# A two-branch decoder layer on eight cores: operand waits split, GpSimd's taps put ahead of its casts, the conditioning loads issued from ScalarE

## The chip, the cores and the metric

The kernel runs on all 8 NeuronCores of one Trainium2 chip. Each core computes one sequence of the batch of 8 by itself; no core talks to another. Two groups of four cores (0 to 3, 4 to 7) each share a die. The metric is device time in microseconds of the slowest core, from launch to end.

## The reference

For each sequence, x is 4096 x 1024 in float32. The layer is:

```
mod = c @ w_ada + b_ada;  shift, scale, gate = split(mod, 3)
h = rmsnorm(x, g_pre) * (1 + scale) + shift
p = h @ w_in                      # 8 blocks of 1024 columns: value, glu, za, u, v, zb, ga, gb
A: a = value * sigmoid(glu); y = causal depthwise conv of width 31; y = silu(layernorm(y)) * silu(za); y @ w_conv_out
B: u = gelu(u); v = layernorm(gelu(v)); s = tril(W_s) v + b_s inside chunks of 128 positions, per head
   (u * s * silu(zb)) @ w_sgu_out
merged = sigmoid(ga) * yA + sigmoid(gb) * yB
x = x + gate * (merged @ w_o);  out = rmsnorm(x, g_final)
```

So TensorE has eleven 1024 x 1024 projections of 4096 positions to do, beside the convolution, the position mixing and the transposes.

## The kernel before, in words

The 4096 positions are worked on in NT = 8 tiles of 512, in three passes over all tiles, after a head. TensorE's unit of work is a job: eight matmuls (kc = 0 to 7, 128 rows of the contraction each) that add up in one PSUM bank of 128 x 512. `channels()` makes a job whose output rows are channels (line 313), `tokens()` one whose output rows are positions (line 319). `bank_jobs()` lists all jobs of the kernel in TensorE's order; job n uses bank n modulo 7, and `begin()` waits until the reader of job n - 7 has freed that bank. Every engine runs its own program in its own order, and semaphores tie them: `pe_job` counts finished jobs, `d_...` are VectorE's (DVE) counters, `a_...` ScalarE's (ACT), `p_...` GpSimd's (POOL), `l_...` landings of DMAs (16 for each).

**Head.** SyncE's queue (SP) loads constants (`cst`, `cols`), the first tile of x in four pieces (`x_load(0)`), eight pieces of 1 MB of `w_ada` (the columns of shift and scale), and then the first four column blocks of `w_in` in eight pieces of 1 MB, one for each kc, in float32. Those pieces have four buffers (`w32`), so piece kc waits from the fifth on until DVE and POOL have cast piece kc - 4 to bf16 (`d_w`, `p_w`). TensorE multiplies c with each `w_ada` piece as it lands (line 494); between piece 4 and piece 5 it makes the first five transposes of x (line 339). DVE turns the sums into the columns `a_col` and `shift_col` (lines 767 to 777) and only then starts its casts (line 783). ACT writes h transposed from the eight transposes (line 557). `head()` then holds seven banks open and adds one kc after another as h and the weights come (line 355).

**Pass 1, `glu(i)`:** value and glu blocks, and the transposes of later tiles between them (`turn_jobs`). DVE multiplies value with the sigmoid (line 834) and has the row statistics and the normalization of later tiles of x between them (lines 730 to 751, `row_steps`). In tile 3, after column group j = 1, two jobs "wsb" multiply a matrix of ones with the masked W_s, and DVE combines their sums with b_s into `Cb` in eight instructions (line 849); they stand after j = 3 in DVE's program. Results go to DRAM as `a_d`.

**Pass 2, `mix(i)`:** jobs zb, v, u, the position mixing s, gb and yb, and the convolution of the finished `a_d`, eight jobs "cv" a tile. For cv(g) the tile `zum` must have landed (`a_load`, semaphore `l_ap`), and POOL must have made the tap table of g: `taps(g)` (line 1083) spreads the taps of g over 768 columns; there are NSLOT = 5 slots, and taps(g) waits from the sixth on for cv(g - 5). The slots lie where weights of pass 1 were, so the first five wait for the last job of pass 1. POOL also issues the DMAs that load weights and cast them on the way (`arrive`, line 1067), and computes the power -1/2 for each row statistic (line 1073). DVE finishes us[:, j, :] = u * s * silu(zb) in `uf(j)` (lines 955, 962, semaphore `d_uf`), and job yb(i, 0) needs all eight j as its eight kc.

**Pass 3:** jobs za, o, ga and ya. ya(i, 0) needs all eight products of DVE's `gate_conv` (`d_yz`), and the output job o(i, 0) all eight merged rows `msC` (`d_ms`). The o jobs of tile i are made between the za jobs of tile i + 1; only those of the last tile follow ya at once. DVE adds them to x (line 1021), ACT squares (line 670), DVE and POOL make the norm, DVE scales in two halves a row block (line 1012, `d_out`), and SP stores each row block of 128 x 1024 (line 1219).

Of the kernel before, what the change touches and what calls it, by code (L numbers as in the profile page):

```python
# [10 lines left out]
D = 1024  # L11
S = 4096
T = 512
NT = S // T
# [77 lines left out]
def build_nc():  # L92
# [3 lines left out]
    wada_d = dt_in("w_ada", [D, 3 * D])  # L96
# [206 lines left out]
    with nc.Block() as block:  # L303
        @block.tensor
        def _(pe):
# [4 lines left out]
                    pe.wait_ge(s, val)  # L310
                return banks[n % NRING]

            def channels(bank, w, lc, src):
                for kc in range(8):
                    last = pe.matmul(bank[:, :], w[:, kc, lc * 128:(lc + 1) * 128], src[:, kc, :],  # L315
                                     start=(kc == 0), stop=(kc == 7))
                last.then_inc(pe_job, 1)

            def tokens(bank, src, c, w):
                for kc in range(8):  # L320
                    last = pe.matmul(bank[:, :], src[:, kc, c * 128:(c + 1) * 128], w[:, kc, :],  # L321
                                     start=(kc == 0), stop=(kc == 7))
                last.then_inc(pe_job, 1)
# [68 lines left out]
            def mix(i):  # L392
# [56 lines left out]
                for j in range(8):  # L449
                    if j + 4 < 8:  # L450
                        channels(begin("gb", i, j + 4), slot(11), j, h)
                    if j == 0:
                        pe.wait_ge(d_uf, 8 * i + 8)
                    channels(begin("yb", i, j), slot(12 + j // 4), j % 4, us)

            def conv(g):
                b = g // 8
# [60 lines left out]
            def out_job(i, n):  # L518
                if n == 0:
                    if i == 0:  # L520
                        pe.wait_ge(l_wo[0], 16)
                        pe.wait_ge(l_wo[1], 16)
                    pe.wait_ge(d_ms, 8 * i + 8)
                tokens(begin("o", i, n // 2, n % 2), msC, n // 2, wo[n % 2])

            for i in range(NT):
                pe.wait_ge(l_h[i % 2], 16 * (i // 2 + 1))
                for n in range(8):
                    channels(begin("za", i, n), piece_of("win", 4 + n // 4, i), n % 4, hTc[i % 2])
                    if i > 0 and n >= 2:  # L530
                        out_job(i - 1, n - 2)
                if i > 0:
                    out_job(i - 1, 6)
                    out_job(i - 1, 7)
                ga_job(i, 0)
                ga_job(i, 1)
                for j in range(8):
                    if j + 2 < 8:
                        ga_job(i, j + 2)
                    w = piece_of("wco", j // 4, i)  # L540
                    if j == 0:
                        pe.wait_ge(d_yz, 8 * i + 8)
                    channels(begin("ya", i, j), w, j % 4, yn[i % 2])
            for n in range(8):
                out_job(NT - 1, n)

# [1 line left out]
        def _(act):  # L548
# [11 lines left out]
            def sg_free(kind, i, j):  # L560
# [3 lines left out]
                elif (kind, i) != ("gg", 0):  # L564
                    k0, i0 = sg_groups[sg_groups.index((kind, i)) - 1]
                    act.wait_ge(sg_reader[k0], 8 * i0 + j + 5)

            act.wait_ge(d_init, 1)
            act.activation(out=sg[0][:, 0:1], in_=neghalf[:, 0:1], func=AF.Sigmoid)
            act.wait_ge(d_ada, 2)  # L570
# [142 lines left out]
        def _(dve):  # L713
# [113 lines left out]
            def glu(i):  # L827
                aTi = aTile(i)
                for j in range(8):
# [8 lines left out]
                    if i == 2 and j == 5:  # L838
# [1 line left out]
                        dve.tensor_tensor(out=wsTm[:, :, :], in0=v32[0].rearrange("p (h t) -> p h t", h=8),  # L840
                                          in1=maskT.unsqueeze(1).to_broadcast([128, 8, 128]),
                                          op=ALU.mult).then_inc(d_ws, 1)
                    if i == 3 and j == 3:
                        dve.wait_ge(l_bs, 16)
                        for half in range(2):
                            bank = job("wsb", half)
                            for hh in range(4):
                                h = half * 4 + hh
                                dve.scalar_tensor_tensor(
                                    out=Cb[:, h, :], in0=bank[:, hh * 128:(hh + 1) * 128], scalar=col(C_SLB, h),  # L850
                                    in1=v32[1][:, h * 128:(h + 1) * 128],
                                    op0=ALU.mult, op1=ALU.add).then_inc(d_cb, 1)
# [211 lines left out]
        def _(pool):  # L1064
# [30 lines left out]
            for q in range(1, NT):  # L1095
# [11 lines left out]
                if q == 6:  # L1107
                    pool.wait_ge(pe_job, at[("tr", NT - 2, 7)] + 1)
                    pool.dma_start(out=cwp, in_=cwp_d).then_inc(l_cwp, 16)
            for k in range(2):  # L1110
                pool.wait_ge(l_ap[k], 16)
            arrive(11, 12, 13)
            pool.wait_ge(l_cwp, 16)
            pool.wait_ge(pe_job, at[("gv", NT - 1, 7)] + 1)
            for g in range(NSLOT):
                taps(g)
            for i in range(NT):
                if i == 0:
                    for g in range(NSLOT, 8):
# [16 lines left out]
        def _(sp):  # L1136
# [75 lines left out]
            def xf_load(i, c):  # L1212
                if i > 0:
                    sp.wait_ge(l_st[c], 16 * i)
                sp.dma_start(out=xrow[c], in_=xs_d[i, c * 128:(c + 1) * 128, :]).then_inc(l_xf[c], 16)

            def store(i, c):
                sp.wait_ge(d_out, 8 * i + 2 * c + 2)
                sp.dma_start(out=outs_d[i, c * 128:(c + 1) * 128, :], in_=xrow[c]).then_inc(l_st[c], 16)
# [1 line left out]
            sp.dma_start(out=cst.ap(), in_=cst_d).then_inc(l_const, 16)  # L1221
            sp.dma_start(out=cols.ap(), in_=cols_d).then_inc(l_const, 16)
            x_load(0)
            for kc in range(8):
                sp.dma_start(out=ada_st[kc], in_=wada_d[kc * 128:(kc + 1) * 128, 0:2 * D]).then_inc(l_ada[kc], 16)  # L1225
            for kc in range(8):
                if kc >= 4:
                    sp.wait_ge(d_w, 2 * (kc - 4) + 2)
# [74 lines left out]
            for i in range(NT):  # L1303
# [5 lines left out]
                if i + 1 < NT:  # L1309
# [3 lines left out]
                        m_load(i + 2)  # L1313
                    if i + 2 < NT:
                        y_load(i + 2)
            for c in range(4):
                store(NT - 1, c)
            for c in range(4):
                sp.wait_ge(l_st[c], 16 * NT)
    return nc  # L1320


# [58 lines left out]
```

## Time and profile before

| | us |
|---|---|
| three timed runs | 1568.82, 1415.31, 1416.22 |
| median | 1416.22 |
| the profiled execution | 1430.19 |
| its longest span, first to last instruction (core 3) | 1428.6 |
| its shortest span (core 6) | 1402.1 |
| TensorE busy on core 3 | 1366.0 (96%) |
| DVE, ACT, POOL busy on core 3 | 780.1, 475.7, 207.6 |

The profile shows one execution, on the core that took longest. Against its span of 1428.6 us the execution took 1430.19, so 1.6 us lie outside the instructions. TensorE is busy nearly throughout, so only the time in which it stands still, or runs at a lower clock, can be had back. A stall counts only with the wait that ends it last. The cores of this execution fall in two sets: 0, 1, 6 and 7 have spans of 1402 to 1405 us and a mean granted clock of 0.99; 2 to 5 have 1424 to 1429 us and 0.97. The profile's line of the granted clock shows where.

### The profile page before, as it was taken

The numbers are of one execution on the slowest core, as the hardware profiler recorded it, in microseconds if no ns is written. First come the engines' busy times: TensorE is split into PE (matmuls) and PEld (weight loads), VectorE is DVE, ScalarE is ACT, GpSimd is POOL, SyncE is SP. The second block draws the span as 40 slices with busy tenths as digits, with TensorE's granted clock in tenths as the row PEclk, the third lists the DMA queues.
The fourth block names the chain that finished last, engine by engine and source line by source line (L and its number), as shares of the span: only waits on it lengthen the run. The fifth ranks groups of instructions, "written<-read, shape, count | busy, mean of one in ns | idle before, by whom it ended". The sixth has DMA issues, their size and how long they took to land.

```text
span 1428.6 us, 20968 instructions; the slowest of 8 cores (1402.1 to 1428.6 us)
## 1 busy us (share of the span) xinstructions
PE 1366.0 (96%) x6863; PEld 649.9 (45%) x6863; DVE 780.1 (55%) x1421; ACT 475.7 (33%) x794; POOL 207.6 (15%) x198
## 2 busy tenths in 40 slices
PE   2799999998999999999999999999999999999997
PEld 0345455544444454545444454544444444444443
DVE  3374544414636447474656657465665665655744
ACT  0233233323223242333324242424434334334432
POOL 1321111104212022121212012110000000000000
PEclk9899999998888899999999999999999999999999
DMA  9979867749142292746634351396344454454431
GB/s 290 306 209 203 184 147 157 144 126 152 44 97 45 37 139 41 125 74 102 105 78 101 71 137 38 104 294 171 80 143 150 138 155 119 159 166 104 148 118 60
DMA packets 217402, 187.79 MB, mean 131 GB/s; under 512 B 137488, under 2 KB 189008, under 8 KB 211024
## 3 DMA queue, kind: packets, MB, share of 16 engines
q1 hardware_dynamic: 195904, 161.80, 41.9%
q0 software_dynamic: 16784, 18.35, 10.6%
q10 hardware_dynamic: 4608, 6.29, 1.6%
q8 instruction: 58, 0.95, 0.3%
q14 instruction: 48, 0.39, 0.1%
HBM read 152.31 MB, written 58.75 MB: 148 GB/s over the span
## 4 chain that ended last, share of the span: by engine, by line
PE 86%; DVE 5%; DMA 4%; issue 2%; SPq 1%; POOL 1%; DVEq 0%; ACT 0%; POOLq 0%; ACTq 0%
PE ps L315 64%; PE ps L321 8%; PE ps L330 7%; DMA sb_hT<-w_in 3%; PE ps L468 3%; PE ps L339 2%; DVE sb_t L955 2%; DVE sb_us L950 1%; DMA sb_W<-a_d 1%; SPq L1225 1%; PE ps L427 1%; PE ps L480 1%; DVE sb_us L962 0%; DVE sb_small L730 0%; DVE sb_small L731 0%
## 5 line engine op out<-in xcount | busy, mean ns | idle before, releaser
L315 PE MATMUL ps<-sb_hT,sb_W 128*128 128x512 bf16 x3008 | 702.2, 386 | 1.1 <-DVE sb_t L955 0.7
L315 PEld LDWEIGHTS ps<-sb_hT,sb_W 128*128 128x128 bf16 x3008 | 295.6, 99 | 336.6 <-issue 45.9
L1073 POOL TENSOR_TENSOR sb_small<-sb_small,sb_neghalf 128x1 f32<-128x1 f32 x96 | 72.9, 759 | 838.9 <-DVE sb_small L1005 453.7
L1083 POOL TENSOR_TENSOR sb_W<-sb_E,sb_xs 128x768 bf16<-128x768 bf16 x64 | 100.1, 1585 | 263.8 <-PE ps L468 263.8
L315 PE MATMUL ps<-sb_us,sb_W 128*128 128x512 bf16 x512 | 121.8, 393 | 4.7 <-DVE sb_us L962 4.7
L330 PE MATMUL ps<-sb_W,sb_t 128*128 128x512 bf16 x512 | 120.7, 393 | 0.8 <-DVE sb_t L907 0.7
L315 PE MATMUL ps<-sb_W 128*128 128x512 bf16 x512 | 118.3, 379 | 0.0
L315 PE MATMUL ps<-sb_aT,sb_W 128*128 128x512 bf16 x512 | 117.4, 379 | 0.0
L864 DVE TENSOR_SCALAR sb_aT<-ps,sb_cols 128x256 bf16<-128x256 f32 x128 | 55.4, 478 | 81.7 <-PE ps L468 81.0
L983 DVE SCALAR_TENSOR_TENSOR sb_ms<-ps,sb_sg 128x512 bf16<-128x512 f32 x56 | 38.4, 690 | 97.6 <-PE ps L315 97.6
L315 PEld LDWEIGHTS ps<-sb_us,sb_W 128*128 128x128 bf16 x512 | 51.1, 101 | 70.9 <-issue 26.8
L583 ACT ACTIVATE sb_sg<-ps 128x512 bf16<-128x512 f32 x64 | 37.9, 598 | 134.4 <-PE ps L315 117.8
L330 PEld LDWEIGHTS ps<-sb_W,sb_t 128*128 128x128 bf16 x512 | 50.7, 101 | 64.6 <-issue 19.0
L315 PEld LDWEIGHTS ps<-sb_W 128*128 128x128 bf16 x512 | 50.1, 98 | 60.4
L315 PEld LDWEIGHTS ps<-sb_aT,sb_W 128*128 128x128 bf16 x512 | 50.1, 98 | 60.5
L557 ACT ACTIVATE sb_hT<-ps,sb_shift_col,sb_a_col 128x512 bf16<-128x512 f32 x64 | 45.9, 775 | 85.3 <-PE ps L339 44.1
L633 ACT ACTIVATE sb_sg<-ps 128x512 bf16<-128x512 f32 x56 | 33.4, 597 | 119.2 <-DVE sb_ms L983 97.2
L661 ACT ACTIVATE sb_W<-sb_xs,sb_cols 128x512 bf16<-128x512 f32 x64 | 58.3, 922 | 42.9 <-DVE sb_xs L898 42.8
L1037 DVE TENSOR_TENSOR sb_W<-sb_W 128x512 bf16<-128x512 bf16 x64 | 27.2, 426 | 75.6 <-ACT sb_W L685 74.5
L628 ACT ACTIVATE sb_sg<-ps 128x512 bf16<-128x512 f32 x64 | 38.2, 597 | 87.0 <-PE ps L315 85.7
L321 PE MATMUL ps<-sb_W,sb_us 128*128 128x512 bf16 x256 | 60.5, 379 | 1.6 <-DVE sb_us L1056 1.6
L950 DVE TENSOR_TENSOR sb_us<-sb_us,sb_sg 128x512 bf16<-128x512 bf16 x64 | 60.5, 972 | 1.6 <-ACT sb_sg L628 1.3
(124 smaller groups left out, 1348.8 us busy)
## 6 DMA issues: line engine op xcount, KB each, us to landing
sb_xs<-x SPq DMA_DIRECT2D x16, 512.0 KB, 12.6
sb_W<-w_ada SPq DMA_DIRECT2D x8, 1024.0 KB, 23.6
hT_d<-sb_hT SPq DMA_DIRECT2D x8, 1024.0 KB, 8.3
sb_W<-w_in POOLq DMA_DIRECT2D x8, 1024.0 KB, 18.0
sb_hT<-hT_d SPq DMA_DIRECT2D x64, 128.0 KB, 5.4
y_d<-sb_aT SPq DMA_DIRECT2D x16, 512.0 KB, 4.3
mb_d<-sb_ms SPq DMA_DIRECT2D x64, 128.0 KB, 2.9
sb_W<-y_d SPq DMA_DIRECT2D x8, 1024.0 KB, 15.3
```

The costliest lines, as they stand in the source:

```text
L315: last = pe.matmul(bank[:, :], w[:, kc, lc * 128:(lc + 1) * 128], src[:, kc, :], start=(kc == 0), stop=(kc == 7))
L321: last = pe.matmul(bank[:, :], src[:, kc, c * 128:(c + 1) * 128], w[:, kc, :], start=(kc == 0), stop=(kc == 7))
L330: last = pe.matmul(bank[:, :], hv[c % 2][:, kc, :], slot(8 + half)[:, kc, :], start=(kc == 0), stop=(kc == 7))
L468: last = pe.matmul(bank[:, h * MP:(h + 1) * MP], w[:, k * 128:(k + 1) * 128], zum[b % 2][:, 2 * (g % 8) + h, 2 - q:2 - q + MP], start=(q = ...
L557: act.activation(out=hT[i % 2][:, kc, :], in_=bank[:, :], func=AF.Identity, bias=shift_col[:, kc:kc + 1], scale=a_col[:, kc:kc + 1]).then_ ...
L628: act.activation(out=sg[j % 4], in_=bank[:, :], func=AF.Gelu).then_inc(a_u, 1)
L661: act.activation(out=yn[i % 2][:, j, :].rearrange("q (m h) -> q m h", h=2), in_=strip_order(t32b[j % 2]), func=AF.Silu, bias=col(C_CLB, j) ...
L864: last = dve.tensor_scalar(out=yr[:, g % 8, sl], in0=bank[:, sl], scalar1=cols[:, 64 + 2 * g + h:65 + 2 * g + h], scalar2=None, op0=ALU.add)
L950: dve.tensor_tensor(out=us[:, j, :], in0=us[:, j, :], in1=sg[j % 4], op=ALU.mult).then_inc(d_uz, 1)
L983: dve.scalar_tensor_tensor(out=msA[:, j, :], in0=bank[:, :], scalar=2.0, in1=sg[j % 4], op0=ALU.mult, op1=ALU.mult).then_inc(d_mb, 1)
L1073: pool.tensor_tensor(out=rstd1[k][:, :], in0=tmp1[k][:, :], in1=neghalf[:, 0:1], op=ALU.pow).then_inc(p_pow, 1)
L1083: pool.tensor_tensor(out=o, in0=E8.ap().unsqueeze(1).unsqueeze(3).to_broadcast([128, 2 * NQ, 8, NP]), in1=cwp6[:, g, :, :].unsqueeze(2).to ...
```

## The change

It has six parts. (1) `channels()` and `tokens()` can take a semaphore and a base, and then wait ahead of each of the eight matmuls for one operand more. The first yb job and the first ya job of each tile and the first o job of each tile use it in place of one wait for all eight. (2) POOL makes the first five tap tables ahead of the waits for `l_ap` and the three weight DMAs. (3) DVE combines the mask sums after j = 1 of tile 3 in place of j = 3. (4) The eight `w_ada` loads are issued from ACT's queue as its first instructions. (5) SP waits for the fifth `w_ada` piece ahead of its first `w_in` piece. (6) The last two row blocks are stored in two halves each.

```diff
-            def channels(bank, w, lc, src):
+            def channels(bank, w, lc, src, ready=None):
                 for kc in range(8):
+                    if ready is not None:
+                        pe.wait_ge(ready[0], ready[1] + kc + 1)
                     last = pe.matmul(bank[:, :], w[:, kc, lc * 128:(lc + 1) * 128], src[:, kc, :],
                                      start=(kc == 0), stop=(kc == 7))
...
-                    if j == 0:
-                        pe.wait_ge(d_uf, 8 * i + 8)
-                    channels(begin("yb", i, j), slot(12 + j // 4), j % 4, us)
+                    channels(begin("yb", i, j), slot(12 + j // 4), j % 4, us, (d_uf, 8 * i) if j == 0 else None)
...
-                    pe.wait_ge(d_ms, 8 * i + 8)
-                tokens(begin("o", i, n // 2, n % 2), msC, n // 2, wo[n % 2])
+                tokens(begin("o", i, n // 2, n % 2), msC, n // 2, wo[n % 2], (d_ms, 8 * i) if n == 0 else None)
...
-                    if j == 0:
-                        pe.wait_ge(d_yz, 8 * i + 8)
-                    channels(begin("ya", i, j), w, j % 4, yn[i % 2])
+                    channels(begin("ya", i, j), w, j % 4, yn[i % 2], (d_yz, 8 * i) if j == 0 else None)
...
+            for kc in range(8):
+                act.dma_start(out=ada_st[kc], in_=wada_d[kc * 128:(kc + 1) * 128, 0:2 * D]).then_inc(l_ada[kc], 16)
             act.wait_ge(d_init, 1)
...
-                    if i == 3 and j == 3:
+                    if i == 3 and j == 1:
                         dve.wait_ge(l_bs, 16)
...
-            for k in range(2):
-                pool.wait_ge(l_ap[k], 16)
-            arrive(11, 12, 13)
             pool.wait_ge(l_cwp, 16)
             pool.wait_ge(pe_job, at[("gv", NT - 1, 7)] + 1)
             for g in range(NSLOT):
                 taps(g)
+            for k in range(2):
+                pool.wait_ge(l_ap[k], 16)
+            arrive(11, 12, 13)
...
+            def store_half(c, half):
+                sp.wait_ge(d_out, 8 * (NT - 1) + 2 * c + half + 1)
+                sl = slice(half * 512, (half + 1) * 512)
+                sp.dma_start(out=outs_d[NT - 1, c * 128:(c + 1) * 128, sl], in_=xrow[c][:, sl]).then_inc(l_st[c], 16)
...
             x_load(0)
-            for kc in range(8):
-                sp.dma_start(out=ada_st[kc], in_=wada_d[kc * 128:(kc + 1) * 128, 0:2 * D]).then_inc(l_ada[kc], 16)
+            sp.wait_ge(l_ada[4], 16)
...
-            for c in range(4):
-                store(NT - 1, c)
+            for c in range(2):
+                store(NT - 1, c)
+            for c in range(2, 4):
+                store_half(c, 0)
+                store_half(c, 1)
```

GpSimd's program between pass 1 and pass 2, before. `sb_W<-w_in` and `sb_W<-w_sgu_out` are the casting weight DMAs, `sb_W<-sb_E,sb_xs` the tap tables.

```order
L1067 DMA sb_W<-w_in 128x8x512 [waits s_l_ap0,s_l_ap1]
L1067 DMA sb_W<-w_sgu_out 128x8x512 x2
L1083 TENSOR_TENSOR sb_W<-sb_E,sb_xs 128x768 [waits s_l_cwp,s_pe_job]
L1083 TENSOR_TENSOR sb_W<-sb_E,sb_xs 128x768 x4
L1083 TENSOR_TENSOR sb_W<-sb_E,sb_xs 128x768 [waits s_pe_job] x3
```

The same place in the changed program:

```order
L1084 TENSOR_TENSOR sb_W<-sb_E,sb_xs 128x768 [waits s_l_cwp,s_pe_job]
L1084 TENSOR_TENSOR sb_W<-sb_E,sb_xs 128x768 x4
L1068 DMA sb_W<-w_in 128x8x512 [waits s_l_ap0,s_l_ap1]
L1068 DMA sb_W<-w_sgu_out 128x8x512 x2
L1084 TENSOR_TENSOR sb_W<-sb_E,sb_xs 128x768 [waits s_pe_job] x3
```

Five tables moved ahead of the wait for the loaded convolution input; the last three stayed behind the DMAs.

VectorE's program in tile 3 of pass 1, before (j = 1 begins at the first row; `sb_xs<-sb_xs,sb_small` normalizes a row block of x, `sb_ms<-ps,sb_sg` is the product of value and sigmoid):

```order
L834 TENSOR_TENSOR sb_ms<-ps,sb_sg 128x512 [waits s_pe_job,s_a_sgg]
L730 BN_STATS sb_small<-sb_xs 128x6 [waits s_l_x0_3]
L731 BN_STATS sb_small<-sb_xs 128x6
L733 BN_AGGR sb_small<-sb_small 128x2 [waits s_d_step]
L736 SCALAR_TENSOR_TENSOR sb_small<-sb_small 128x1 [waits s_d_step]
L739 TENSOR_SCALAR sb_small<-sb_small 128x1 [waits s_d_step]
L751 TENSOR_SCALAR sb_xs<-sb_xs,sb_small 128x1024 [waits s_p_pow]
L834 TENSOR_TENSOR sb_ms<-ps,sb_sg 128x512 [waits s_pe_job,s_a_sgg]
L751 TENSOR_SCALAR sb_xs<-sb_xs,sb_small 128x1024 [waits s_p_pow]
L834 TENSOR_TENSOR sb_ms<-ps,sb_sg 128x512 [waits s_pe_job,s_a_sgg]
L849 SCALAR_TENSOR_TENSOR sb_Cb<-ps,sb_cols,sb_vv 128x128 [waits s_l_bs,s_pe_job]
L849 SCALAR_TENSOR_TENSOR sb_Cb<-ps,sb_cols,sb_vv 128x128 x3
```

The same place in the changed program, from the statistics of j = 1 on:

```order
L740 TENSOR_SCALAR sb_small<-sb_small 128x1 [waits s_d_step]
L752 TENSOR_SCALAR sb_xs<-sb_xs,sb_small 128x1024 [waits s_p_pow]
L850 SCALAR_TENSOR_TENSOR sb_Cb<-ps,sb_cols,sb_vv 128x128 [waits s_l_bs,s_pe_job]
L850 SCALAR_TENSOR_TENSOR sb_Cb<-ps,sb_cols,sb_vv 128x128 x3
L850 SCALAR_TENSOR_TENSOR sb_Cb<-ps,sb_cols,sb_vv 128x128 [waits s_pe_job]
```

The eight `Cb` instructions stand two products and one normalization earlier; the last normalization of that tile of x now comes behind them.

## Rows read from the trace of the kernel before

**Rows 1.** The page: TensorE's granted clock in 40 slices of 35.7 us, in tenths.
```profile
PEclk9899999998888899999999999999999999999999
```

**Rows 2.** Cores: span and mean granted clock.
```profile
core 0: 1404.8 us, clock 0.990
core 3: 1428.6 us, clock 0.970
```

**Rows 3.** TensorE's waits, core 3: line, waited for, total us, times, longest.
```profile
PE ps L494 <- DMA sb_W<-w_ada: 27.7, 6, 22.2
PE ps L468 <- POOL sb_W L1083: 5.5, 1, 5.5
PE ps L315 <- DVE sb_us L962: 4.7, 5, 1.0
PE ps L321 <- DVE sb_us L1056: 1.6, 1, 1.6
PE ps L339 <- DVE sb_Cb L849: 1.6, 1, 1.6
```

**Rows 4.** TensorE's waits, core 0.
```profile
PE ps L315 <- DVE sb_us L962: 6.7, 7, 1.0
```

**Rows 5.** Timeline of TensorE, core 3, head: start, us, line, count, idle before.
```profile
42.95 1.07 PE L494 MATMUL ps<-sb_W,sb_t 128*32 128x512 f32 x8 [1.54 <-DMA sb_W<-w_ada]
...
68.03 1.67 PE L355 MATMUL ps<-sb_hT,sb_W 128*128 128x512 bf16 x7 [1.01 <-DVE sb_W L783]
```

**Rows 6.** Windows, core 3: stretch, length, busy of five engines, PEclk, DMA share, GB/s.
```profile
44.00:48.00 4.00, 1.06 (x6) 0.68 (x4) 2.12 (x6) 0.87 (x2) 1.19 (x2) 0.68 0.79 268
48.00:52.00 4.00, 2.79 (x12) 2.42 (x12) 1.62 (x5) 4.00 (x7) 1.96 (x3) 0.50 0.75 238
```

**Rows 7.** Timeline of SP's queue, core 3, head.
```profile
3.96 11.29 SPq L1225 DMA_DIRECT2D sb_W<-w_ada  x8
```

**Rows 8.** Timeline of VectorE, core 3, tile 3 of pass 1.
```profile
165.38 1.00 DVE L751 TENSOR_SCALAR sb_xs<-sb_xs,sb_small 128x1024 f32<-128x1024 f32 x1
...
168.83 2.15 DVE L849 SCALAR_TENSOR_TENSOR sb_Cb<-ps,sb_cols,sb_vv 128x128 f32<-128x128 f32 x8
```

**Rows 9.** Timeline of TensorE at that stall: core 3 (two rows), then core 1.
```profile
167.88 0.60 PE L339 MATMUL ps<-sb_cst,sb_xs 128*128 128x128 f32 x4
...
171.13 5.30 PE L315 MATMUL ps<-sb_hT,sb_W 128*128 128x512 bf16 x16 [0.41 <-DVE sb_Cb L849]
...
172.17 3.61 PE L315 MATMUL ps<-sb_hT,sb_W 128*128 128x512 bf16 x16 [0.41 <-DVE sb_Cb L849]
```

**Rows 10.** Timeline of TensorE, core 3, begin of the convolution.
```profile
324.04 1.89 PE L330 MATMUL ps<-sb_W,sb_t 128*128 128x512 bf16 x8
331.42 1.44 PE L468 MATMUL ps<-sb_W 128*128 128x256 bf16 x6 [5.49 <-POOL sb_W L1083]
```

**Rows 11.** Timeline of GpSimd, core 3, at the same place.
```profile
327.06 0.87 POOL L1067 DMA_DIRECT2D sb_W<-w_in  x1 [63.05 <-DMA sb_W<-a_d]
...
329.68 11.62 POOL L1083 TENSOR_TENSOR sb_W<-sb_E,sb_xs 128x768 bf16<-128x768 bf16 x8
```

**Rows 12.** Line 1179, core 3, 300 to 345: issues (ns, starts) and time to landing.
```profile
L1179 SPq DMA_DIRECT2D sb_W<-a_d x2: 789/2054/3320, 314.4 to 315.5; - x2
...
DMA to landing us min/median/max: 8.0/9.5/11.1
```

**Rows 13.** Timelines of VectorE and TensorE, core 0, at a yb(i, 0).
```profile
460.11 0.69 DVE L962 TENSOR_TENSOR sb_us<-sb_t,sb_us 128x512 bf16<-128x512 f32 x1
...
461.05 1.89 PE L315 MATMUL ps<-sb_us,sb_W 128*128 128x512 bf16 x8 [1.04 <-DVE sb_us L962]
```

**Rows 14.** Timeline of TensorE, core 3, a job with a wait ahead of every matmul.
```profile
91.03 1.67 PE L366 MATMUL ps<-sb_hT,sb_W 128*128 128x512 bf16 x7
92.91 0.38 PE L366 MATMUL ps<-sb_hT,sb_W 128*128 128x512 bf16 x1 [0.21 <-ACT sb_hT L557]
```

**Rows 15.** The stores of `out` after 1410, core 3: time to landing.
```profile
DMA to landing us min/median/max: 2.6/2.7/2.7
```

More of the change, by code:

```diff
@@ L317, in channels, with tokens @@
                 last.then_inc(pe_job, 1)
-            def tokens(bank, src, c, w):
+            def tokens(bank, src, c, w, ready=None):
                 for kc in range(8):
+                    if ready is not None:
+                        pe.wait_ge(ready[0], ready[1] + kc + 1)
                     last = pe.matmul(bank[:, :], src[:, kc, c * 128:(c + 1) * 128], w[:, kc, :],
@@ L1315, in _ @@
                         y_load(i + 2)
+            for c in range(2):
[3 more added lines that the diff above has]
+                store_half(c, 1)
             for c in range(4):
-                store(NT - 1, c)
-            for c in range(4):
-                sp.wait_ge(l_st[c], 16 * NT)
+                sp.wait_ge(l_st[c], 16 * NT + (16 if c >= 2 else 0))
     return nc
```

## The prediction

> **What bounds the kernel now.** I read the page first, then the spans of the cores, then TensorE's waits, and at each wait the timelines of the engines around it. TensorE is busy for 1366.0 of 1428.6 us on core 3, so the change can only win what TensorE loses by standing still or by a lower clock. Its waits name the places [rows 3]: 27.7 us for the conditioning weights in the head, 5.5 us for the first tap table, 4.7 us in five stalls for `us`, 1.6 us for the last `msC`, 1.6 us for the bank that the mask sums hold. Each part of the change goes for one of these. The granted clock shows a second loss [rows 1]: it is near full but for six slices, some 340 to 500 us, with an 8. Cores 2 to 5 have that stretch and cores 0, 1, 6 and 7 don't, and core 3's span is 1428.6 us against core 0's 1404.8 [rows 2]: the stretch costs up to 24 us.
>
> The sum is made on the profiled execution, 1430.19 us (span 1428.6 and 1.6 outside). The median of the runs shown, 1416.22, lies 14 us below it, between what core 0's span would give (1406) and core 3's. I carry the sum over to the median.
>
> **Split waits.** Of the 24 jobs that get them (first yb, ya and o of eight tiles), only those that stall can win. At yb(i, 0) TensorE stood still from 460.01 to 461.05, DVE's last `uf` ran from 460.11 for 0.69 us [rows 13], and `uf(6)` was through about 1.4 us earlier. After the change seven matmuls (7 x 0.216 us = 1.5 us) are free to run in the 1.04 us of the stall and beyond, and the eighth finds its operand ready: the whole stall goes. That is 4.7 us on core 3 [rows 3] and 6.7 us on core 0 [rows 4]. Next late is nothing: DVE waits for TensorE at yb, so its next operation only comes earlier. At the last o job the stall is 1.6 us [rows 3] and seven matmuls run in it: 1.5 us. The ya jobs show no stall: nothing. The other seven o jobs come long after their operands: nothing.
> What does a wait that is already met cost? Nothing by the nearest row: in the one job that has a wait ahead of each matmul, seven matmuls take 1.67 us from the first start to the last end, at 0.38 us for one, so (1.67 - 0.38) / 6 = 0.215 us from start to start, and the eighth waits 0.21 us for its operand alone [rows 14]. That job uses the same form. I take 0 for all 168 added waits. Bounds: below zero is excluded, since a wait does no work; above see the second rival.
>
> **Taps ahead of casts.** On core 3 v(0, 0) starts at 324.04 and takes 8 x 0.216 = 1.7 us, then cv(0) waits 5.49 us for POOL [rows 10]. POOL waited for both convolution tiles until 327.06, issued three weight DMAs until 329.68 and then made eight tables in 11.62 us, 1.45 us each [rows 11]. After the change five tables are made from the end of pass 1 (about 311) until 318. What is late next is the landing of zum(0): issued at 314.4, the quicker of the two loads takes 8.0 us [rows 12], so it is there at about 322.4, before 325.8. The stall of 5.5 us goes whole. Behind it, cv(0) needed 1.44 us for six matmuls of 256 columns [rows 10] that take 0.65 us at full clock, and the next job ran slow as well, another 1.3 us: the clock had fallen to half in the stall. So TensorE and with it DVE's first convolution output come 7.6 us earlier. Then POOL: the weight DMAs keep their time (327.06 to 329.68), three more tables follow, and only then comes the power for the first row statistics of v. Its tables ended at 329.68 + 11.62 = 341.3 and would end at 329.68 + 3 x 1.45 = 334.0, so the power is 7.2 us earlier, and DVE's chain from there on is of fixed length. Cover: the weights of these DMAs are needed after 375, and they do not start later. I take 7.2, bounds 5.5 (the stall alone) and 7.6.
>
> **Mask sums at once.** The stall is 1.6 us at a transpose and 0.41 us at the next job [rows 3, 9]. The eight `Cb` instructions take 2.15 us [rows 8] and would start where the work of j = 1 ends, some 4 us earlier than now, long before their bank is asked for at 168.5. But they then stand ahead of the last normalization of that tile of x, which ran until 166.4 [rows 8] and would end at 168.4, and the first transpose of that tile asks for it at 167.88 [rows 9]. So a new stall of 0.5 us comes in front: 1.5 us won. After the old stall sixteen matmuls took 5.30 us on core 3 and 3.61 us on core 1 [rows 9]: the first ran at half clock for a while. With a stall of 0.5 us I expect the 3.61: 1.7 us more. Bounds for this part 1.0 and 3.7.
>
> **Conditioning from ScalarE's queue.** In the head TensorE has the last sums from 42.95, and the last `w_in` group at 68.03 after a wait for its cast [rows 5]. So the head ends with weights, and weights are bytes: 0.26 + 2 + 8 + 8 MB must land. The DMA share is near 1 except from 44 to 52 us, 0.79 and 0.75 at 268 and 238 GB/s [rows 6], because the fifth `w_in` piece waits for DVE's first cast, and DVE casts only after the sums. SP's queue took 11.29 us to issue the eight loads [rows 7]; on ACT's queue that time hides, since ACT has no other work before the sums. The sums would come some 6 us earlier, because no `w_in` bytes run beside the last `w_ada` pieces. In turn `w_in` starts only after the fifth piece has landed, at about 34, and not at 15. The bytes are the same, so the first four pieces still land at 46 to 48, the queue runs dry there for some 2 us once more, and the last piece comes perhaps a little earlier. I take 1.0 us won. Bounds: 3 us lost (a second dry time at 35) and 5 us won (the dry time of 44 to 52 gone and x(1) kept behind the weights).
> A rule of the Trainium skill speaks against this part: "DMA: Bandwidth & Descriptors", section "Issuing engines are not separate DMA queues", says that DMAs started by different engines run on the same 16 DMA engines and interleave, and that only issue time is saved. By it alone this part would give 0, and the sum 1 us less.
>
> **Last stores by halves.** The last store lands 2.7 us after its issue for 512 KB [rows 15]. With 256 KB left I take 0.2 us won, between 0.6 won and 0.2 lost (two more issues on SP's queue).
>
> **Sum.** Core 3: 4.7 + 1.5 + 7.2 + 1.5 + 1.7 + 1.0 + 0.2 = 17.8 us. Core 0: 2 us more at `us`, 19.8. Between them, 18: the profiled execution would become 1412 and the median 1416.2 - 18 = **1398 us**, 1.3% faster. All lower bounds together give 12 us won (1404), all upper ones 25 (1391).
>
> **Rivals.**
> (a) The slow stretch changes. It begins just behind the half-clock time after the tap stall, on four cores of eight. If the jump from half to full clock calls it, a kernel without that stall loses less of it. What a core like core 0 would give is 1406 us before, so 10 us of the median may be such clock: 1398 - 10 = 1388. For it speaks the place. Against it: cores 0, 1, 6 and 7 had the same stall and no such stretch.
> (b) The stretch stays and lengthens, since the cores stand still less. If the slowest core gets 5 to 10 us more of it, the time is 1403 to 1408. Against it: TensorE is just as busy after 500 us, and the clock is full there [rows 1]. The Trainium skill ("TensorE: Matmul & The Clock Gate", section "Seeing it yourself") tells of a peak-current limit that lowers the clock of a whole die for as long as several of its cores run dense matmuls. This trace agrees in part only: the lower clock comes on cores of both dies, but core 0 keeps 0.990 beside core 3 with 0.970 on its own die [rows 2], and it ends while the load goes on.
> (c) Slower than before: a wait ahead of each matmul keeps the next weight load from being made ready. At the full 0.38 - 0.216 = 0.16 us of a matmul that nothing overlaps, 168 x 0.16 = 27 us: 1398 + 27 = 1425. It decides from 18 / 168 = 0.11 us for each wait. The job of rows 14 shows 0 for its seven, so it is unlikely.
> (d) The head loses: the late start of `w_in` shows in full, and the sum is 14: 1402.
> (e) The change does not do what it says at `us`: DVE ends all eight so close together that only part of each stall goes. Half of 4.7 to 6.7 us lost: 1401.
>
> **How the numbers follow.** The sum as it stands 0.50, (a) 0.17, (b) 0.11, (c) 0.02, (d) 0.12, (e) 0.08. The likeliest is 1398. The range 1386 to 1408 takes in the bounds, (a), (d), (e) and most of (b). A measurement of this kernel can tell about 2% from no change, 28 us: faster needs 1388 or less, which is most of (a) and a bit of the sum's low end, 0.16; slower needs 1445, 0.01; within 2% is the rest, 0.83.
>
> **What would show it.** Right: TensorE's waits without the 5.5, the 4.7 and the 1.6 at line 321; the tap tables from 311; cv(0) at 326 and six matmuls in about 0.8 us; a wait of about 0.5 us for a normalization before the transposes of tile 4, and sixteen matmuls in 3.6 us behind it; the last `w_ada` group at about 37, and the last `w_in` group near 67. Wrong: matmuls of yb(i, 0) further apart than 0.216 us; a new wait of cv(0) for `l_ap`; a last `w_in` group after 71; slices with an 8 elsewhere or more of them.

## The result and the profile after

The changed kernel takes 1399.23 us, median of four runs (1395.55 to 1402.77), against 1416.15 for the kernel before: a ratio of 0.988, with a 95% interval of 0.985 to 0.992. That is 16.9 us won of 18 forecast. The profiled execution took 1400.74 us.

Since a run is some 20 us or more longer whenever a pair of cores has a long stretch of lower clock, I set below the lowest time of a kernel against the lowest of the kernel before on the same chip, and on the last chip, where cores 0 to 3 stayed near 0.97 in every run, the spans of cores 4 to 7.

First the cores of the changed kernel: span and mean granted clock.

```profile
core 0: 1387.8 us, clock 0.982
core 3: 1399.0 us, clock 0.976
core 4: 1380.8 us, clock 0.995
```

Core 0 is 17.0 us shorter than in [rows 2] and core 3 29.6 us. On core 3 some of that is clock: the granted clock has no run of slices with an 8 any more, where [rows 1] had five in a row (321 to 500 us).

```profile
PEclk8799999999999999999999999999999999999999
```

TensorE's waits on core 3, to set against [rows 3]:

```profile
PE ps L496 <- DVE sb_t L761: 14.1, 1, 14.1
PE ps L496 <- DMA sb_W<-w_ada: 12.2, 4, 4.6
PE ps L343 <- DVE sb_xs L752: 6.4, 1, 6.4
PE ps L359 <- ACT sb_hT L556: 2.1, 1, 2.1
```

The 5.5 us for the tap table, the five stalls for `us`, the 1.6 at the last o job and the 1.6 for the bank of the mask sums are all gone. What stands there now lies in the head: 14.1 us for `sb_t`, which DVE copies from the constants, and 6.4 us for the first normalized rows of x. The kernel before had neither wait. One further wait, 1.3 us for ACT at line 482, is new on core 3, but the kernel before has it on other cores (1.9 us on core 0).

The head itself, in TensorE's timeline of core 3 (start, us, line, count, idle before), against [rows 5]:

```profile
48.28 1.06 PE L496 MATMUL ps<-sb_W,sb_t 128*32 128x512 f32 x8 [1.38 <-DMA sb_W<-w_ada]
...
71.41 2.00 PE L359 MATMUL ps<-sb_hT,sb_W 128*128 128x512 bf16 x7 [0.85 <-DVE sb_W L784]
```

The last `w_ada` group starts at 48.28 where it had started at 42.95, and the last `w_in` group ends at 73.4 where it had ended at 69.7. The head got slower, by 3.7 us on this core. Its windows (five engines' busy time, clock, DMA share, GB/s) set against [rows 6]:

```profile
44.00:48.00 4.00, 2.90 (x18) 0.52 (x16) 0.00 (x0) 0.00 (x0) 0.00 (x0) 0.79 0.79 272
48.00:52.00 4.00, 1.69 (x12) 0.61 (x12) 1.20 (x4) 0.00 (x0) 2.28 (x4) 1.00 0.43 178
52.00:56.00 4.00, 2.79 (x12) 2.42 (x12) 3.59 (x9) 3.77 (x6) 1.68 (x3) 0.57 0.17 51
```

Before, the shares from 44 to 56 were 0.79, 0.75 and 0.99:

```profile
52.00:56.00 4.00, 3.05 (x8) 1.14 (x9) 1.98 (x4) 0.59 (x1) 2.89 (x4) 0.54 0.99 324
```

Now they are 0.79, 0.43 and 0.17. The DMA engines stand idle for 6.4 us of these twelve, in a stretch whose end is set by bytes.

VectorE's timeline tells why (core 3):

```profile
13.40 0.17 DVE L759 CAST sb_E<-sb_cst 128x8 bf16<-128x8 f32 x1 [11.88 <-DMA sb_cols<-cols]
...
49.88 0.69 DVE L768 COPY sb_t<-ps 128x512 f32<-128x512 f32 x1 [10.14 <-PE ps L496]
...
52.01 1.42 DVE L784 CAST sb_W<-sb_W 128x512 bf16<-128x512 f32 x4
```

The small constants land only at 13.4, since ACT's eight loads of 1 MB are on the engines at the same time. DVE gets the sums at 49.9 and casts its first `w_in` piece at 52.0. SP sent four pieces from 31.47 on and its next at 52.89, behind that cast:

```profile
31.47 1.07 SPq L1235 DMA_DIRECT2D sb_W<-w_in  x2
...
52.89 0.98 SPq L1235 DMA_DIRECT2D sb_W<-w_in  x2
```

The other places. The convolution begins without a stall (TensorE, core 3, against [rows 10]):

```profile
328.66 2.14 PE L334 MATMUL ps<-sb_W,sb_t 128*128 128x512 bf16 x8
330.63 0.82 PE L470 MATMUL ps<-sb_W 128*128 128x256 bf16 x6
```

From the start of v(0, 0) to that of cv(0) it is 1.97 us where it had been 7.38. The eight matmuls of v(0, 0) still ran in a short piece at 0.81 on this core and take 2.14 us; the six of cv(0) take 0.82 us, against 1.44 in [rows 10]. POOL, at the same place, against [rows 11]:

```profile
314.59 7.52 POOL L1084 TENSOR_TENSOR sb_W<-sb_E,sb_xs 128x768 bf16<-128x768 bf16 x5 [46.54 <-PE ps L317]
330.43 0.94 POOL L1068 DMA_DIRECT2D sb_W<-w_in  x1 [8.32 <-DMA sb_W<-a_d]
```

And a yb(i, 0), on core 7, TensorE and VectorE, against [rows 13]:

```profile
369.75 1.89 PE L317 MATMUL ps<-sb_us,sb_W 128*128 128x512 bf16 x8
371.48 1.89 PE L317 MATMUL ps<-sb_hT,sb_W 128*128 128x512 bf16 x8
```

```profile
370.00 0.69 DVE L963 TENSOR_TENSOR sb_us<-sb_t,sb_us 128x512 bf16<-128x512 f32 x1
```

TensorE starts the job 0.25 us before DVE even begins the eighth operand, which ends at 370.69. The eight matmuls take 1.89 us, as a job without waits does, and the next starts 1.73 us after it: 0.216 us from matmul to matmul.

### The profile page after: what moved, and what is told of

It is laid out like the page before. It is cut to its first block, busy times and chain, and to the rows that moved or that the text cites. A ratio compares the mean times of both kernels' runs of the same rounds, so it can differ in the third digit from the quotient of the medians.

```text
span 1399.0 us, 21141 instructions; the slowest of 8 cores (1380.8 to 1399.0 us)
## 1 busy us (share of the span) xinstructions
PE 1347.5 (96%) x6863; PEld 646.7 (46%) x6863; DVE 779.3 (56%) x1421; ACT 476.0 (34%) x794; POOL 206.1 (15%) x198
## 4 chain that ended last, share of the span: by engine, by line
PE 92%; DMA 4%; DVE 2%; issue 1%; ACTq 0%; ACT 0%; DVEq 0%; SPq 0%
PE ps L317 70%; PE ps L334 8%; PE ps L325 8%; PE ps L470 3%; DMA sb_W<-w_ada 3%; PE ps L343 2%; DMA sb_hT<-w_in 1%; PE ps L431 1%; PE ps L482 1%; DVE sb_us L951 0%; ACTq L568 0%; DVE sb_W L784 0%; DVE sb_small L731 0%; DVE sb_small L732 0%; DVE sb_aT L835 0%
## 5 line engine op out<-in xcount | busy, mean ns | idle before, releaser
L317 PE MATMUL ps<-sb_hT,sb_W 128*128 128x512 bf16 x3008 | 692.7, 382 | 0.8 <-DVE sb_t L956 0.7
L317 PE MATMUL ps<-sb_W 128*128 128x512 bf16 x512 | 121.3, 386 | 0.0
L317 PE MATMUL ps<-sb_us,sb_W 128*128 128x512 bf16 x512 | 115.7, 379 | 0.0
L334 PE MATMUL ps<-sb_W,sb_t 128*128 128x512 bf16 x512 | 115.1, 381 | 0.0
L865 DVE TENSOR_SCALAR sb_aT<-ps,sb_cols 128x256 bf16<-128x256 f32 x128 | 55.7, 478 | 71.8 <-PE ps L470 71.5
L334 PEld LDWEIGHTS ps<-sb_W,sb_t 128*128 128x128 bf16 x512 | 49.5, 98 | 59.7 <-issue 4.6
## 6 DMA issues: line engine op xcount, KB each, us to landing
sb_W<-w_in POOLq DMA_DIRECT2D x8, 1024.0 KB, 16.3
```

What stands on the lines that cost most here:

```text
L334: last = pe.matmul(bank[:, :], hv[c % 2][:, kc, :], slot(8 + half)[:, kc, :], start=(kc == 0), stop=(kc == 7))
L865: last = dve.tensor_scalar(out=yr[:, g % 8, sl], in0=bank[:, sl], scalar1=cols[:, 64 + 2 * g + h:65 + 2 * g + h], scalar2=None, op0=ALU.add)
```

## The experiments

The theory at the start was that each part acts by itself, and that the head part loses what the others don't explain. The rivals on the head were: SP's wait for the fifth `w_ada` piece; the late constants; the late sums; and the second queue.

**The change without its head part: `w_ada` back on SP's queue, no wait.**

```diff
-            for kc in range(8):
-                act.dma_start(out=ada_st[kc], ...).then_inc(l_ada[kc], 16)
...
-            sp.wait_ge(l_ada[4], 16)
+            for kc in range(8):
+                sp.dma_start(out=ada_st[kc], ...).then_inc(l_ada[kc], 16)
```

> The changed kernel with the eight w_ada loads back on SP's queue, in their old place, and without SP's wait; all other parts kept. Theory 1 (the head part costs what the two profiles show: the last w_ada group at 48.3 in place of 43.0 us, the last w_in group 3.7 us later on core 3 and 2.1 to 4.0 on the others): about 3 us below the changed kernel, 1396 us, and the last w_in group near 69.6. Rival (the head part is neutral or gives 1 us, and the profile fell on a late head): 1399 to 1400.

Measured: 1384.84 us median of four (lowest 1384.28), ratio 0.974 (0.963 to 0.986) to the kernel before. Lowest against lowest it is 20.6 us under it. Core 4, windows:

```profile
44.00:48.00 4.00, 2.79 (x12) 2.42 (x12) 1.67 (x4) 4.00 (x7) 1.61 (x2) 0.50 0.98 348
48.00:52.00 4.00, 2.00 (x10) 1.06 (x12) 1.34 (x3) 1.43 (x3) 1.75 (x3) 0.96 1.03 373
52.00:56.00 4.00, 3.99 (x19) 1.60 (x17) 2.19 (x4) 0.00 (x0) 2.73 (x4) 1.00 0.99 338
```

and TensorE's last `w_ada` and last `w_in` group there:

```profile
39.69 1.06 PE L496 MATMUL ps<-sb_W,sb_t 128*32 128x512 f32 x8 [1.48 <-DMA sb_W<-w_ada]
...
65.40 1.67 PE L359 MATMUL ps<-sb_hT,sb_W 128*128 128x512 bf16 x6 [1.42 <-DVE sb_W L782]
```

On this core the DMA engines are hardly ever idle (on core 1 two windows fall to 0.74 and 0.85); the sums end at 40.8 and the head at 67.1. This version is 20.6 us under the kernel before on the same chip. The changed kernel, on another chip, is 14.9 us under it (see below), so by this comparison its head part costs 5.7 us. The two were not run on one chip.

**The kernel before with the head part alone.**

```diff
+            for kc in range(8):
+                act.dma_start(out=ada_st[kc], ...).then_inc(l_ada[kc], 16)
...
-            for kc in range(8):
-                sp.dma_start(out=ada_st[kc], ...).then_inc(l_ada[kc], 16)
+            sp.wait_ge(l_ada[4], 16)
```

> The kernel before with only the two head parts: w_ada from ACT's queue and SP's wait for the fifth piece. Theory 1: 3 us slower than before, 1419, with the constants landing at about 13 us in place of 4. Rival (neutral, or 1 us won): 1415 to 1416.

Measured: 1410.4 us median of ten, lowest 1407.89, ratio 0.998 (0.992 to 1.004): 3.1 us slower, lowest against lowest. The ratio alone does not tell it from nothing. The seven runs without a long stretch of lower clock do, at 1407.89 to 1410.61 against 1404.84 to 1406.12 for five such runs of the kernel before, and so does the idle DMA time in the trace. Core 5:

```profile
48.00:52.00 4.00, 1.01 (x8) 0.42 (x4) 2.17 (x7) 0.56 (x1) 1.97 (x4) 0.89 0.34 141
52.00:56.00 4.00, 2.79 (x12) 2.42 (x12) 2.80 (x6) 4.00 (x7) 1.61 (x2) 0.50 0.71 231
```

**The kernel before with the tap tables first.** The diff is the one of GpSimd's program above, alone.

> The kernel before with only the five tap tables ahead of the waits and the weight DMAs. Theory 1: cv(0) starts right behind v(0,0), the stall of 5.5 to 6.4 us is gone and 7 us are won: 1409. If the long stretch at a lower clock is called by the jump from half to full clock behind that stall, it is gone as well, and the run is lower still or steadier: down to 1400. Rival (the gain is given back at the later tables): 1411 or more.

Measured: 1397.7 us, lowest 1397.36, ratio 0.983 (0.976 to 0.991): 7.5 us faster, lowest against lowest.

**The kernel before with the split waits alone.** The diffs of `channels()`, `tokens()` and their three callers.

> The kernel before with only the waits for one operand at a time. Theory 1: the stalls of about 1.0 us at yb(i, 0) vanish whole (6.7 us on cores at full clock) and 1.5 us at the last o job: 8 us won, 1408. Rival (each stall only shrinks, or each added wait costs time): 1412 or more, with matmuls of those jobs more than 0.216 us apart.

Measured: 1396.89 us, lowest 1395.73, ratio 0.983 (0.974 to 0.991): 9.1 us faster. The last o job there follows without a gap. It takes 2.08 us where a job without waits takes 1.89, so about 0.2 us of the stall is left inside it:

```profile
1360.69 5.34 PE L317 MATMUL ps<-sb_W 128*128 128x512 bf16 x24
1365.87 2.08 PE L325 MATMUL ps<-sb_W,sb_us 128*128 128x512 bf16 x8
```

**The kernel before with the mask sums after j = 1.**

```diff
-                    if i == 3 and j == 3:
+                    if i == 3 and j == 1:
```

> The kernel before with only the mask sums combined after j = 1 of tile 3. Theory 1: the stall of 1.6 and 0.4 us goes, a new one of at most 0.5 us comes for the last normalization of that tile, and the sixteen matmuls behind take 3.6 us on every core: 1.5 to 3.7 us below the kernel before. Rival (a stall of the same size in front of the transposes): no difference.

Measured: 1402.45 us median of nine, lowest 1401.19, ratio 0.995 (0.989 to 1.001): 2.8 us faster, lowest against lowest. The ratio does not exclude no change, but the six runs without a long stretch lie at 1401.19 to 1402.71, and the five such runs of the kernel before at 1404.01 to 1407.31. DVE and TensorE of core 5 at the transposes of tile 4:

```profile
164.81 2.15 DVE L849 SCALAR_TENSOR_TENSOR sb_Cb<-ps,sb_cols,sb_vv 128x128 f32<-128x128 f32 x8
166.88 0.68 DVE L834 TENSOR_TENSOR sb_ms<-ps,sb_sg 128x512 bf16<-128x512 f32 x1
167.47 0.75 DVE L751 TENSOR_SCALAR sb_xs<-sb_xs,sb_small 128x1024 f32<-128x1024 f32 x1
```

```profile
161.26 7.07 PE L315 MATMUL ps<-sb_hT,sb_W 128*128 128x512 bf16 x32
168.47 1.06 PE L339 MATMUL ps<-sb_cst,sb_xs 128*128 128x128 f32 x8
169.37 3.62 PE L315 MATMUL ps<-sb_hT,sb_W 128*128 128x512 bf16 x16
```

The matmuls ahead of the transposes, in the kernel before (core 3):

```profile
160.97 7.07 PE L315 MATMUL ps<-sb_hT,sb_W 128*128 128x512 bf16 x32
```

The last normalization ends at 168.22 and the first transpose starts at 168.47. The profile records no wait there, but the new stall is there and is 0.3 us long: the transposes start 7.21 us after these 32 matmuls (161.26 to 168.47), where it was 6.91 us before (160.97 to 167.88, [rows 9]), and 0.25 us behind DVE's end, as the job of [rows 13] does (460.80 to 461.05).

**The change again,** on the chip of the mask run and of the next two.

> The changed kernel once more, as the standard for the other runs of this call. Theory 1 (its head alone costs 3 us): by the kernel with the loads back on SP's queue, 1384.6 us, it should stand at 1388 where all cores keep full clock, and at 1396 to 1402 where stretches at 0.81 come. Rival: 1384 to 1385, no price for the head.

Measured: 1390.39 us median of five, lowest 1389.11, ratio 0.988 (0.986 to 0.990); 14.9 us under the kernel before, lowest against lowest.

**The change without SP's wait.**

```diff
-            sp.wait_ge(l_ada[4], 16)
```

> The changed kernel without SP's wait for the fifth w_ada piece: w_ada on ACT's queue, and the first four w_in pieces issued on SP's queue at once behind x. Theory 2 (the loss comes from two queues sharing the DMA engines, so that constants, x and sums all land later, and the four buffers are full while the casts wait for the sums): the constants still land near 13 us, the sums come at 50 or later, the queue runs dry before the fifth w_in piece, and the time stays at that of the changed kernel within 1 us or is worse. Rival (SP's wait starts w_in too late, and that is the loss): the last w_in group 3 us earlier than with the wait, and the time 3 us lower.

Measured: 1391.6 us, lowest 1389.14: no difference. SP's first pieces now go at once, and the next comes no earlier (core 3):

```profile
4.99 1.36 SPq L1234 DMA_DIRECT2D sb_W<-w_in  x2
...
53.71 1.83 SPq L1234 DMA_DIRECT2D sb_W<-w_in  x2
```

So that wait is not the loss. Four pieces fill the four buffers whenever they are sent.

**The change with ACT's loads behind the constants.**

```diff
+            act.wait_ge(l_const, 32)
             for kc in range(8):
                 act.dma_start(out=ada_st[kc], ...).then_inc(l_ada[kc], 16)
```

> The changed kernel with ACT waiting until the constants have landed before it issues the w_ada loads. It takes the late constants (13.4 in place of 3.9 us) away and leaves the sharing of x and w_ada and SP's wait. Theory 2 (the constants only delay the first product; the head ends with the last w_in piece, which the dry queue delays): constants at 4 us, x somewhat earlier, last w_in group within 1 us of the changed kernel, time within 1 us of it. Rival (the late constants are the loss): 2 to 3 us lower than the changed kernel.

Measured: 1389.49 us, lowest 1388.15: at most 1 us. Core 7, DVE and then TensorE:

```profile
3.94 0.17 DVE L760 CAST sb_E<-sb_cst 128x8 bf16<-128x8 f32 x1 [2.43 <-DMA sb_cols<-cols]
```

```profile
39.34 1.07 PE L496 MATMUL ps<-sb_W,sb_t 128*32 128x512 f32 x8 [0.30 <-DMA sb_W<-w_ada]
46.21 1.94 PE L496 MATMUL ps<-sb_W,sb_t 128*32 128x512 f32 x8 [5.80 <-DMA sb_W<-w_ada]
```

The constants are back at 3.9 and seven `w_ada` groups are through at 40.4. Then the last one waits 5.8 us, since `w_in` pieces (sent from 33.15) run beside it. Late constants are not the loss; late sums may be.

**The same, and SP waits for the last `w_ada` piece,** so that nothing of `w_in` runs beside it. This tells late sums from idle DMA engines.

```diff
-            sp.wait_ge(l_ada[4], 16)
+            sp.wait_ge(l_ada[7], 16)
```

> w_ada on ACT's queue behind the landed constants, and SP's w_in pieces only after the last w_ada piece has landed, so that w_in never shares the DMA engines with w_ada. Theory 2 (what costs is that w_in and x share with w_ada and so delay the sums, while the casts that free w_in's buffers wait for the sums): the last product moves from 46 to 49 us back to 38 to 41, there is a short dry time just behind it while w_in starts, and none at 48 to 56; the last w_in group comes near 68, and the time is within 1.5 us of the standard, 4 us below the other two-queue kernels. Rival (a second queue by itself is slower, or the late start of w_in is the loss): 1390 or more.

Measured: the median span of cores 4 to 7 is 1385.3 to 1389.1 us in five of its runs (in the sixth these cores were at 0.97 too), and in the best version, run again beside it, 1380.6 to 1383.0: 5 us more, where the expectation was within 1.5. It missed. On core 6 the last `w_ada` group starts at 41.21, as early as with one queue, and yet the last `w_in` group ends at 74.3:

```profile
36.00:40.00 4.00, 4.00 (x29) 3.24 (x30) 0.00 (x0) 0.00 (x0) 0.00 (x0) 1.00 0.37 158
40.00:44.00 4.00, 2.46 (x24) 0.70 (x16) 0.69 (x1) 0.00 (x0) 0.00 (x0) 1.00 0.13 37
```

The idle DMA time has only moved, from 48 to 56 to 32 to 44 us.

**The best version again,** beside the last three.

> The changed kernel with the w_ada loads back on SP's queue, once more, as the standard of this call. 1384 to 1385 us where all cores keep full clock, with the last product of c at about 40 us and no window below a DMA share of 0.9 before 68 us.

Measured: 1420.88 us median of six, since cores 0 to 3 stayed at 0.97; the median span of cores 4 to 7 was 1380.6 to 1383.0 us in the four runs in which they kept their clock. The sums came as expected (41.8 us, median of the cores), and core 6 ends its head at 66.2. Three cores have one window each with a DMA share of 0.83 to 0.89, which was not expected.

**The best version, with the loads of x(1) held** until the sixth (x1_held5) or the last `w_in` piece (x1_held7) has landed.

```diff
+            sp.wait_ge(l_w32[5], 16)
```

> The standard with SP waiting for the sixth w_in piece to land before it issues the next tile of x, so that less of x runs beside the last w_in pieces. If the head ends with bytes in order, the last w_in group comes 1 to 2 us earlier and the time is 1 to 2 us lower. Rival (x then comes too late for its statistics, or the queue runs dry): no gain or 1 us lost.

> As the one before, with the wait for the last w_in piece: none of the next tile of x runs beside w_in. The last w_in group up to 4 us earlier; x lands some 4 to 8 us after the last piece, and its statistics, the transposes and the store of h behind it on SP's queue come later. Theory: the gain of the weights and the loss at the transposes (2.3 us of waiting for them now) nearly cancel, within 1.5 us of the standard. Rival: the whole 3 us are won.

Measured: median spans of cores 4 to 7 of 1380.3 to 1382.4 us (one run in which they were at 0.95 left out) and 1380.8 to 1384.1 us, heads of core 6 at 66.2 and 65.5. Holding x(1) brings nothing that these spans show; the 1 to 2 us expected of the first did not come.

**What the head follows.** I add the idle DMA time of a core, 4 us times (1 - share) over the fifteen windows from 4 to 64 us (a share above 1 counts as 1), and set it beside the end of its last `w_in` group. Medians of eight cores, in us:

| kernel | last `w_ada` group ends | idle DMA time | last `w_in` group ends |
|---|---|---|---|
| before | 43.4 | 1.9 | 69.2 |
| head_back | 42.2 | 1.2 | 67.7 |
| head_back_again | 41.8 | 1.1 | 67.2 |
| head_const | 47.5 | 5.0 | 71.5 |
| after | 48.8 | 6.5 | 72.3 |
| head_only | 48.8 | 6.7 | 72.8 |
| after_again | 49.1 | 7.2 | 72.7 |
| head_nowait | 49.5 | 7.5 | 73.5 |
| head_wait7 | 41.5 | 6.6 | 73.0 |
| x1_held5 | 42.2 | 1.3 | 67.8 |
| x1_held7 | 42.9 | 3.4 | 68.1 |

Over the 72 cores of the first nine rows a line fits, 66.6 us + 0.87 times the idle time, with 0.9 us scatter. It does not hold for x1_held7, which ends 1.5 us below it: its idle time lies behind the last `w_in` piece (core 6 has a share of 0.29 from 60 to 64), where it delays no weights. head_wait7 separates the two rivals left: sums as early as with one queue, head as late as with two. It also shows that a lower clock of TensorE in the head is not the loss: core 6 there has 1.00 from 4 to 44 us, where core 3 of the changed kernel has 0.50 from 24 to 44. So the head ends with the bytes, plus the time in which no byte moves while weights are still missing. That is read from a fit and from head_wait7, whose own expectation missed; `w_ada` on ACT's queue behind the constants together with `w_in` sent at once, which would test it, was not run. With one queue the `w_in` pieces are already issued behind `w_ada`, and the engines pass from one to the other without a gap, with `w_ada` mostly first. With two queues they either share (late sums, late casts, full buffers, idle engines) or one is held back for the other (idle engines at once).

Part by part, lowest against lowest: taps -7.5, splits -9.1, mask -2.8, head +3.1, together -16.3; the whole change gave -14.9. The three without the head give -19.4, and the best version -20.6. The parts add up to within some 1.5 us, but the head's price does not come out as one number: 3.1 us alone, 5.7 us between the best version and the whole change. The halved stores were not tried alone.

## Why the prediction was right and where it was wrong

- **What bounds it** held: each stall named in [rows 3] outside the head is gone but for 0.2 us at the last o job and 0.3 us at the transposes, and the time followed.
- **Split waits**: forecast 6.2 us on core 3 and 8.2 on core 0, measured 9.1, which is 0.9 more than the larger one and not explained. All stalls at yb went whole, so rival (e) falls. The added waits cost nothing, at 0.216 us from matmul to matmul; rival (c) falls.
- **Taps**: forecast 7.2, measured 7.5. The five tables end at 322.1 and cv(0) finds its operand there. No new wait for `l_ap` came, though POOL itself waited for the loads until 330.43.
- **Mask sums**: forecast 3.2 with a new stall of 0.5 us, measured 2.8 with a stall of 0.3 us. The stall came out smaller since the last normalization took 0.75 us and not the 1.00 of [rows 8]. The gain was a bit less than the sum of the terms all the same.
- **Stores**: 0.2 forecast. From the end of the last o job to the end of the span core 3 had 8.5 us before and has 8.2 now.
- **Head**: here a step failed, in sign. Forecast were sums 6 us earlier, the last group at about 37 and 1.0 us won. Measured were sums 5 us later, the last group at 48.28, and a loss of 3.1 us alone, 5.7 between the best version and the whole change, and 3.7 in the head of core 3: all beyond my lower bound of 3. Rival (d), with its chance of 0.12, had the loss but not its cause, since without SP's wait, so without a late start of `w_in`, the time was the same. The step that failed was "no `w_in` bytes run beside the last `w_ada` pieces": they did, since SP's four pieces go from 31.47, when five of the eight `w_ada` pieces have landed. And ahead of that x and the constants shared the engines with `w_ada`, which I had not put in. Early sums alone would not have saved it: in head_wait7 they end at 41.5, 1.9 us earlier than before and not 6, and the head is still late. The term that carried the loss was the second dry time, which I put at some 2 us and which left 6.4 us idle of twelve.
The issue time that was to be won, 11.29 us of [rows 7], had not been a cost: in the kernel before the DMA share of core 3 is 0.94 to 1.04 in every window from 4 to 44 us, so the engines had no room for an earlier issue.
The Trainium skill's rule in "DMA: Bandwidth & Descriptors", section "Issuing engines are not separate DMA queues", would have given 0 for this part. The trace agrees with the interleaving (the constants went from 3.9 to 13.4 us), and 0 was nearer to what came than my 1.0; the loss on top came from what the interleaving delays.
- **Clock**: rivals (a) and (b) each foresaw one change of the slow stretch. In the profiled execution it is gone, and cores 0 to 3 have short pieces at 0.81 in its place. But the kernel before runs on other chips with and without the stretch, 1404 to 1407 or 1424 to 1428 us, and the best version, which has no tap stall, had it in one run of four (1406.05, cores 4 and 5). So it comes without the tap stall too, which speaks against rival (a) in its strict form. Whether the stall makes it more frequent is open: on the two chips of the part-by-part runs, with runs above 1500 us left out, a pair was 20 us or more longer than the others in 18 of 44 runs of kernels with the stall and in 3 of 20 without it. What calls it is not shown.
- **The sum** came out 1.1 us from the measured 16.9 while one term was 4 us off. That closeness is luck in part. Without head and stores my sum held 16.8 us, and split waits, taps and mask sums gave 19.4 (part by part, above), so the surplus of 2.6 covered most of the 4.1 that the head was off (18 - 4.1 + 2.6 = 16.5). On the other chip the whole change gave 14.9 us.
- **Two slips without weight**: of the six slices with an 8 only five are the long stretch, 321 to 500 us, the sixth lies in the head; and all lower bounds together give 9.5 us on core 3 and 11.5 on core 0, not 12.

## What to carry to other kernels

Ahead of the first job of an accumulating chain, wait for each operand just before its own matmul: in this kernel a wait already met cost nothing (0.216 us from matmul to matmul with and without it), and a stall of 1 us for the last of eight went whole. In a queue's program put the work that gates the bottleneck engine ahead of waits that belong to something later. Before loads are moved to a second queue, look at the DMA share of that stretch: here it was near 1, one queue in the order of need did better than two, and only the windows in which the share fell could be won.

## What the runs showed of the hardware

In these runs the lower clock comes in pairs of cores (0 and 1, 2 and 3, 4 and 5, 6 and 7), sometimes in several pairs at once. In the changed kernel, windows of 6 us over the cores (clock third from the end of the row) show cores 0 and 1 at 0.81 with cores 2 and 3 at full clock, and later the reverse. From 1017 to 1023 us, core 1 and core 2:

```profile
1017.00:1023.00 6.00, 6.00 (x24) 2.47 (x23) 3.03 (x6) 1.52 (x3) 0.00 (x0) 0.81 0.95 330
...
1017.00:1023.00 6.00, 6.00 (x30) 2.70 (x29) 4.02 (x8) 2.01 (x3) 0.00 (x0) 1.00 0.98 296
```

The kernel before has it too: in one of its runs at 1425.48 us cores 6 and 7 have spans of 1423.9 and 1422.8 and all others 1398.2 to 1403.5. The Trainium skill ("TensorE: Matmul & The Clock Gate", section "Seeing it yourself") tells of a limit that takes a whole die; these runs show a pair at the lower clock while the other pair of its die has full clock, in pieces of a few us that end while TensorE is as busy as before.

And small loads are late beside large ones of another queue: 0.26 MB of constants landed by 3.9 us in the kernel before and by 13.4 us beside the 8 MB from ACT's queue.
